# Sixteen weight-sum stores moved among the loads of one queue, and one tile's transposes moved by one product

### What is the reference?

```python
def even_layer(x, norm_g, w_in, conv_w, pool_w, pool_scale, w_out):
    h = rmsnorm(x, norm_g)
    xa, bg, cg, gate_a, u, gate_b = split_cols(h @ w_in, EVEN_SIZES)
    ya = short_conv_mixer(xa, bg, cg, conv_w) * jax.nn.silu(gate_a)
    yb = pool_mixer(u, pool_w, pool_scale) * jax.nn.silu(gate_b)
    return x + jnp.concatenate([ya, yb], axis=-1) @ w_out

def odd_layer(x, norm_g, w_in, ...):
    h = rmsnorm(x, norm_g)
    ... = split_cols(h @ w_in, ODD_SIZES)
    ...
    return x + jnp.concatenate([yc, yd], axis=-1) @ w_out
```

### What was edited?

In the second block (b = 1) the 16 stores stood at half units 4, 6, 8, ... 34. They now stand at 8 to 11, 16 to 19, 24 to 27 and 32 to 35: the four of a row k one half unit apart, and five half units from the last of a row to the first of the next. The wait for all stores to have landed moves from half unit 40 to 46. Separately, in blocks 1 to 3, the transposes of the third tile come after the third part of the odd layer's first product, where they came after the second; those of the fourth tile stay after the fourth part, and a wait ahead of them that the second part already makes is left out.

```diff
@@ -415,9 +415,9 @@
                 load_raw(place, 0)
             for b in range(1, NB):
                 for i in range(HALVES1):
-                    if b == 1 and i >= 4 and i % 2 == 0 and i < 36:
-                        save_combined((i - 4) // 2)
-                    if b == 1 and i == 40:
+                    if b == 1 and 8 <= i < 40 and i % 8 < 4:
+                        save_combined(4 * (i // 8 - 1) + i % 8)
+                    if b == 1 and i == 46:
                         for place in range(2):
                             sp.wait_ge(s_comb_saved[place], 16 * 8)
                     if b < NB - 1 or i + SLOTS < HALVES1:
@@ -807,12 +807,10 @@
                         if kp == 0:
                             pe.wait_ge(s_hlo, 2 * tile(tt) + 2)
                         value_part(kp, tt)
-                        if tt == 1:
-                            if kp == 0:
+                        if kp == 1 and tt < 2:
+                            if tt == 0:
                                 pe.wait_ge(s_res, b * 8 + 8)
-                            else:
-                                pe.wait_ge(s_hlo, 2 * tile(1) + 2)
-                            transposes(tile(kp + 2), kp + 2, first_bank=ODD_BANK[kp + 2])
+                            transposes(tile(tt + 2), tt + 2, first_bank=ODD_BANK[tt + 2])
```

### What did one profiled run look like?

How to read it: one execution, slowest core, us unless ns; L and a number is a source line. 1 busy time by engine, 2 the same in 40 slices (tenths; PEclk the granted TensorE clock), 3 DMA queues, 4 the chain that set the end, 5 groups by cost and what they waited for, 6 DMA issues and landing times.

```text
span 1700.9 us, 21546 instructions
## 1 busy us (share of the span) xinstructions
PE 1664.7 (98%) x8024; PEld 1383.3 (81%) x8024; DVE 823.4 (48%) x1430; ACT 498.5 (29%) x1171; POOL 393.7 (23%) x511
## 2 busy tenths in 40 slices
PE   8999999999988999999999999999999999999998
PEld 8887788888777788888888878888888888888886
DVE  3655335675423364457342265256633236345742
ACT  2000223562200023457320012336531001243731
POOL 8777674447545100000010001000001000100000
PEclk9999999999999999999999999999999999999999
DMA  8887688658786785543676568644467667754444
GB/s 284 307 284 268 216 283 229 219 183 282 298 300 236 248 328 198 172 151 124 229 245 201 193 204 303 212 155 135 135 235 258 195 188 275 266 171 141 136 161 149
DMA packets 172108, 374.08 MB, mean 220 GB/s; under 512 B 33216, under 2 KB 84928, under 8 KB 172000
## 3 DMA queue, kind: packets, MB, share of 16 engines
q1 hardware_dynamic: 149312, 345.03, 59.8%
q10 hardware_dynamic: 22688, 27.64, 5.4%
HBM read 286.57 MB, written 86.05 MB: 219 GB/s over the span
## 4 chain that ended last, share of the span: by engine, by line
PE 91%; DMA 3%; DVE 2%; POOL 2%; ACT 1%; issue 1%; SPq 0%; POOLq 0%; ACTq 0%; DVEq 0%
PE bank L574 14%; PE bank L575 14%; PE bank L576 14%; PE pair_a L574 5%; PE pair_a L576 5%; PE pair_a L575 5%; PE pair_c L574 4%; PE pair_c L576 4%; PE pair_c L575 4%; PE pair_b L574 4%; PE pair_b L575 4%; PE pair_b L576 4%; DMA slot<-split_weights 2%; PE pair_a L953 2%; PE pair_c L936 2%; PE pair_b L850 1%
## 5 line engine op out<-in xcount | busy, mean ns | idle before, releaser
L574 PE MATMUL bank<-h_hi,slot 128*128 128x512 f32 (+1 forms) x976 | 384.4, 394 | 11.2 <-DMA slot<-split_weights 10.8
L576 PE MATMUL bank<-h_hi,slot 128*128 128x512 f32 (+1 forms) x976 | 380.0, 389 | 0.0
L575 PE MATMUL bank<-h_lo,slot 128*128 128x512 f32 (+1 forms) x976 | 379.8, 389 | 0.0
L470 POOL TENSOR_TENSOR rs<-sums,eps 128x1 f32<-128x1 f32 x48 | 11.4, 238 | 970.9 <-ACT junk L1033 970.9
L574 PEld LDWEIGHTS bank<-h_hi,slot 128*128 128x128 f32 x976 | 185.4, 190 | 50.4 <-DMA slot<-split_weights 10.9
L576 PEld LDWEIGHTS bank<-h_hi,slot 128*128 128x128 f32 x976 | 185.2, 190 | 38.1
L575 PEld LDWEIGHTS bank<-h_lo,slot 128*128 128x128 f32 x976 | 185.5, 190 | 37.6 <-issue 1.0
L499 POOL TENSOR_TENSOR slot<-stages,slot 128x512 fp32r<-128x512 f32 x132 | 181.9, 1378 | 11.0
L497 POOL TENSOR_SCALAR slot<-stages 128x512 fp32r<-128x512 f32 x132 | 93.0, 704 | 119.3 <-issue 105.2
L574 PE MATMUL pair_a<-h_hi,slot 128*128 128x512 f32 x256 | 101.5, 396 | 2.5 <-DMA slot<-split_weights 2.5
L576 PE MATMUL pair_a<-h_hi,slot 128*128 128x512 f32 x256 | 99.8, 390 | 0.0
(11 more groups left out here) (325 smaller groups left out, 3268.3 us busy)
## 6 DMA issues: line engine op xcount, KB each, us to landing
slot<-split_weights SPq DMA_DIRECT2D x384, 512.0 KB, 4.1
split_weights<-slot SPq DMA_DIRECT2D x132, 512.0 KB, 4.2
slot<-combined_weights SPq DMA_DIRECT2D x48, 512.0 KB, 4.9
stages<-in_even_w_in SPq DMA_DIRECT2D x48, 256.0 KB, 3.7
stages<-in_odd_w_in SPq DMA_DIRECT2D x36, 256.0 KB, 3.3
stages<-in_even_w_out SPq DMA_DIRECT2D x32, 256.0 KB, 3.9
result<-res ACTq DMA_DIRECT2D x16, 512.0 KB, 6.4
combined_weights<-keys SPq DMA_DIRECT2D x16, 512.0 KB, 6.8
```

The source lines that it names most:

```text
L574: t.matmul(dst, l_hi, r_hi, start=start, stop=False)
L575: t.matmul(dst, l_hi, r_lo, start=False, stop=False)
L576: return t.matmul(dst, l_lo, r_hi, start=False, stop=stop)
```

### How fast was the old version?

| what | value |
|---|---|
| time, median of 3 runs | 1701.55 us (1699.75 to 1704.34) |
| the profiled execution: its time, its span | 1702.74 us, 1700.9 us |
| TensorE busy | 1664.7 us, 98% of the span |
| chain of work that ended last: TensorE, DMA | 91%, 3% |
| SyncE's queue waiting for GpSimd's sums (line 393), 440 to 720 us | 72.2 us in 13 waits, longest 15.1 us |
| matmuls of 512 columns, start to start, where the granted clock is 1.00 | 0.23 us |
| granted TensorE clock, 500 to 528, 528 to 556, 556 to 575, 575 to 600 us | 0.88, 0.98, 0.85, 1.00 |
| store of a sum, issue to landing, median | 6.8 us |
| load of a half unit, issue to landing, median | 4.1 us |

### Did it help?

New time over old: 0.9891, so faster.

| | before | after |
|---|---|---|
| median | 1700.65 us (4 runs) | 1681.49 us (4 runs) |
| ratio, 95% interval | | 0.9891 (0.9864 to 0.9918) |
| the profiled execution: its time, its span | 1702.74, 1700.9 us | 1682.28, 1680.5 us |
| stalls of TensorE for a slot, 490 to 600 us | 4.48, 2.52, 5.52 us | none |
| SyncE's waits for GpSimd's sums | 72.2 us, longest 15.1 | 36.8 us, longest 7.3 |

The account below looks back on a forecast made before the run. It took TensorE as the bound, fed through six slots by SyncE's queue, which stops at stores awaiting sums. Stalls of 18 us less 8 remaining gain 10 us, the transposes 1 us: 1692 us predicted, range 1684 to 1699.

Parts of the forecast that it names:

- three stalls in the second block: TensorE starves for a slot for 4.48, 2.52 and 5.52 us; with the lower clock after two, about 18 us.
- a later start removes the first stall: Second block: first sum ready at 467.8 us, SyncE arrives near 469 at half unit 8; the 4.48 us stall goes.
- the pace of 26.7 us a group: Second block: four stores with reload and sums keep taking 26.7 us against TensorE's 22, so lag grows 5 us a group.
- the term of 8 us: Second block: the last two groups of stores still stall in pieces of 1 to 3 us, about 8 us in all.
- stores one half unit apart might delay the loads among them: Second block: three groups stall twice each, some 30 us for the 18, ending near 1713 us; slower given chance 0.07.
- pieces of 1 to 3 us show no lower clock: Second block: remaining stalls of that size bring no low clock behind them, judged from the 2.52 us stall.
- the transposes give 1 us: Third tile, three blocks: waits for VectorE, 2.0 us together, go; its own product may give a little back; 1 us gained.

### Why the prediction missed

The main cause of the outcome is that SyncE, which issues the weight loads and the stores of the sums in one order, no longer stands at a missing sum for so long that TensorE's six slots run empty: TensorE's stalls of 4.48, 2.52 and 5.52 us and the lower clock behind two of them, some 18 us, are gone. The new spacing does the larger part: with the stores spaced as after the change but begun at half unit 4 as before, the kernel took 1690.05 us against 1702.64. With the old spacing, begun at half unit 8, it took 1696.59, and with both 1683.12 us. The transposes add a little: moved alone they gave 1699.18 us.

- That three stalls in the second block, with the lower clock behind two of them, cost some 18 us: right. They are all gone, and the stores alone brought 19.5 us.
- That a later start removes the first stall, since the first sum is ready at about the time at which SyncE arrives: right. With the start at half unit 8 alone the stall of 4.48 us near 501 us was gone, though one of 5.15 us came near 537 us.
- **That the change keeps the pace of 26.7 us a group, so that the lag grows by 5 us each time and about 8 us of stalls remain: this is the step that failed.** The pace fell to 24.2 us, and the term of 8 us measured nothing: no stall was left between 490 and 600 us. The pace was read as a fixed chain of store, reload and sums, but the reload in it took longer with the old spacing. With two loads between stores GpSimd waited 7.6, 7.7 and 9.1 us for the last raw quarter of a row; with one load between them it waited 5.0, 4.8 and 5.9 us after the change, and 5.0, 6.1 and 5.1 us with the old start. With the old spacing and the new start the pace stayed at 27.1 us, after a first group of 31 us; with the new spacing and the old start it was 23.2 us in the mean. So the spacing sets it. Against 22 us for TensorE's eight half units the lag now grows by some 2 us a group (24.2 - 22): SyncE stood 3.6, 5.1 and 7.3 us at the first store of the second, third and fourth row, where it had stood 13.6, 12.1 and 15.1 us, and the slots cover that.
- That stores one half unit apart might delay the loads among them and cost more than they save, 1713 us: it did not happen. A like effect shows, small, with all four stores of a row at one place: new stalls of 1.3 to 1.8 us, and 1686.89 us where the kernel before took 1701.74 beside it.
- That pieces of 1 to 3 us show no lower clock: too simple, though it cost the sum nothing here. With the new spacing from half unit 4 a stall of 2.02 us was followed by about eight matmuls 0.43 us apart.
- That the transposes give 1 us, 2.0 us of waits less something given back: right in kind. The waits of 0.7 us went in all three blocks, and something came back, though not at the third tile's own product: just ahead of the transposes TensorE now waited for a load, 1.6 us in three blocks with the transposes moved alone, 0.6 us in one block with the whole change. Alone the change of order gave 2 to 5 us by its interval; the trace accounts for 0.4 of them, and the rest is open.

Why the reload lands sooner is argued, not shown. In the kernel before the DMA engines ran full, at 417 GB/s, for the 11 us around the fourth store and its reload, with two loads issued between the stores and two right behind. Fewer bytes in that time should leave the reload more of the engines. But two things do not fit so simple an account. With no load between the stores the reload came no sooner than with one (GpSimd waited 6.6, 4.7 and 5.9 us); there the loads that were held back go out right behind the reload and may slow it, yet with the new spacing from half unit 4 five loads went out within 3 us behind it, and GpSimd started 4.6 to 5.7 us after its issue. And with the old spacing from half unit 8 GpSimd started 6.8 us after the first such issue while the engines moved 312 GB/s, where after the change it started 4.6 us after it with 331 GB/s moved. The cause stays open.

### What carries over to other kernels?

In a queue that issues strictly in order, a transfer that waits for another engine's result stops every prefetch behind it: place it where that result is already there, and leave the distance that the producer needs between one batch and the next. A pace read from a trace in which the queue is stopped and the DMA engines are full by turns (417 GB/s, then none for 6 us) is no constant of the work: moving the transfers changes the durations in it. Stalls for data cost more than their own length where the lower clock follows: here 12.5 us of stalls stood for 18 us.

### What did the hardware show that was not expected?

The lower clock does not follow from the length of a stall alone. TensorE's timeline with the new spacing of the stores from half unit 4, the transposes as before (rows left out are single matmuls):

```profile
465.94 0.50 PE L574 MATMUL pair_a<-h_hi,slot 128*128 128x512 f32 x1 [2.02 <-DMA slot<-split_weights]
...
467.64 0.63 PE L574 MATMUL pair_a<-h_hi,slot 128*128 128x512 f32 x1
468.07 0.63 PE L575 MATMUL pair_a<-h_lo,slot 128*128 128x512 f32 x1
...
470.61 0.39 PE L575 MATMUL pair_a<-h_lo,slot 128*128 128x512 f32 x1
```

A stall of 2.02 us is followed, from 467.2 to 470.6 us, by starts 0.43 us apart, more than a microsecond after the stall's end; the granted clock from 468 to 471 us is 0.57. The stall of 3.04 us with the transposes moved alone did the same (starts 0.42 to 0.43 us apart from 531.5 to 534.0 us), that of 4.48 us in the kernel before at once, and behind that of 2.52 us in the kernel before and that of 2.10 us with the old spacing from half unit 8 no such start is found. The two spacings for 512 columns, 0.43 and 0.23 us, stand in the kernel before where the granted clock is 0.50 (501 to 507 us) and 1.00 (508 to 528 us). The Trainium skill names two levels, 1.2 and 2.4 GHz, in "TensorE: Matmul & The Clock Gate", section "What's actually happening"; this trace agrees.
